# A two-layer streaming encoder step: layer one's mixing in three regions instead of two, the first with one token tile

## The chip, the core and the metric

The kernel runs on one core of one Trainium2 chip. The metric is the device time of one execution in microseconds (us); lower is better. Engines are named as in the profile: PE is TensorE (PEld its weight loads), DVE is VectorE, ACT is ScalarE, POOL is GpSimd, and SP is the engine whose queue issues most plain DMAs.

## What is computed

640 tokens of 1024 channels (512 of a prompt, 128 of 8 streams with 16 each) go through two layers, all in fp32. A layer first mixes tokens and then channels. The reference, cut to that:

```python
h = rmsnorm(x, ln1_w) * (1.0 + sc1) + sh1          # sh1, sc1, g1, sh2, sc2, g2 = silu(c) @ w_mod + b_mod
z, xbc, dt, lx, ly, g_ssd, g_lru = split(h @ w_in)
y_ssd = rmsnorm(ssd_scan(silu(conv(xbc)), softplus(dt + bias), ...) * silu(z), ssd_norm_w)
y_lru = rglru(conv(lx), ...) * gelu(ly)
merged = sigmoid(g_ssd) * (y_ssd @ w_br_ssd) + sigmoid(g_lru) * (y_lru @ w_br_lru)
x = x + g1 * (merged @ w_out)
h = rmsnorm(x, ln2_w) * (1.0 + sc2) + sh2
q = h @ wq                                          # 8 heads of 256
v1, i1 = top_k(q1 @ k1.T, 16); v2, i2 = top_k(q2 @ k2.T, 16)
sv, si = top_k(v1[:, None] + v2[None, :], 16)       # 16 of 256 sums, per head
e = i1[si // 16] * 128 + i2[si % 16]                # 8 x 16 = 128 experts of 16384 for each token
act = gelu(h . u[e]) * softmax(sv)
x = x + g2 * sum(act * v[e])
```

After the second layer a last RMSNorm follows. Scan states and convolution tails are outputs too. Both scans carry a state from each token to the next, so the mixing of a later tile needs that of the earlier ones.

## The kernel before

**Experts.** Tokens are in tiles of 128; 5 tiles a layer, 10 in all, numbered 0 to 9 (tile 4 and tile 9 hold the streams). Each token has 128 experts, so a tile has 128 *units*: for each, POOL issues an indirect DMA (L659) that gathers one expert row pair (u and v, 8 KB) for each of the 128 tokens, 1.05 MB, into one of 8 ring buffers. Then DVE multiplies u with the token's row `hrow` and sums (L1968), ACT applies gelu and the gate and builds a diagonal (L1428 to L1438), and PE multiplies the diagonal with v into PSUM (L1067). Two units are a *pair*; (t, p) is pair p (0 to 63) of tile t. A gather waits until PE has used the row pair of 8 units before.

**Regions.** The mixing runs in *regions* of one to three tiles. Each has stages, each stage some steps: norm (N1), X (the conv input of the SSD branch, 10 weight tiles), S (the SSD scan, 6 steps a token tile), Z (8 weight tiles), LX (8), LRU (8, and 8 small gate tiles), M (merge, 32), OUT (8) with the second norm (N2), and Q (16: queries, the scores and the choice of experts). A weight tile is 512 KB, and every region loads all 90 of its layer again through four slots `wslot` from SP's queue (L501). In `project` (L668) the weights are stationary and the activations of the region move: eight matmuls of 384 or 256 columns a weight tile. Before the change there are two regions a layer: region 0 mixes tiles 0 to 2, region 1 tiles 3 and 4; `CUT` says that the first gives out tiles 0 and 1 (M to Q), and the second tiles 2 to 4. Regions 2 and 3 are those of layer two.

**Modulation.** In region 0, 24 chunks of `w_mod` (2 MB each, L510) stream through the ring buffers too. A chunk is 16 short matmuls (L704), a copy by ACT (L1162), four small ones (L712) and an addition by DVE (L1561); `MOD_AT` puts each in a step of N1, X or Z to LX.

**Choosing.** The first tile of a region's output, `TILE0`, chooses its experts within the Q stage; its units run in two *passes* of four heads each, so that gathers can begin when four heads are chosen. The other tiles keep their best keys, and their choice (24 pieces on DVE) is spread over pairs from `choice_at` on. Chosen numbers go to `units` by 16 small DMAs a pass on SP's queue (`spread`, L592), for which the first gather waits.

**Order.** Nothing is scheduled at run time. `plan()` (L144) writes out a list of entries (a pair or none, and region steps), and every engine's program follows that list. The first region runs alone, until Q's step 14; then two pairs accompany each step. `window(pairs, steps, at, till)` spreads steps by their `SHARE` over given pairs. Layer two's first norm is split (`EARLY`): tiles 0 and 1 are done beside tile 2's last pairs.

```python
    window(first[:-2], steps_of(1)[:half[1]], 0, len(first) - 2)
    window(first[-2:] + pairs_of(2)[:12], steps_of(1)[half[1]:], 0, 12)
    window(pairs_of(2)[12:50], [], 0, 1)
    window(pairs_of(2)[50:], [(EARLY, i - BASE[EARLY]["X"]) for i in range(BASE[EARLY]["X"])], 1, 13)
    window(pairs_of(3, 4)[:124], steps_of(2)[:half[2]], 9, 124)
    window(pairs_of(3, 4)[124:] + pairs_of(5)[:12], steps_of(2)[half[2]:], 0, 14)
    last = TILE0[3]
    free = pairs_of(*range(5, last))[12:]
```

A wait is on a counter: `at(name, n, i)` is the value after item i of round n.

## Time and profile before

| | |
|---|---|
| median of 3 runs | 4477.21 us (4465.02 to 4480.32) |
| the profiled execution's own time | 4474.27 us |
| its span, first to last instruction | 4472.5 us |
| granted TensorE clock, mean | 0.803 of full speed |
| busy share of the span | PE 71%, DVE 63%, ACT 33%, POOL 33% |
| DMA moved | 1610.96 MB, mean 360 GB/s |
| first indirect gather issued | 622.7 us |

Where DVE begins pairs: (0,16) at 716.9 us, (2,9) at 1567.5, (3,11) at 1896.0, (5,12) at 2690.5. The windows further down are cut at such places. Stages of the regions begin, by the pair beside them, at: region 1 N1 (0,16), X (0,19), M (0,60), Q (1,42), ending at (2,9); region 2 X (3,11) 1896.0, S (3,23) 1980.9, Z (3,37) 2059.8, LRU (3,57), M (4,5) 2247.5, OUT (4,33) 2430.2, Q (4,43) 2495.7, ending (5,9) 2683.6; region 3 N1 (5,12) 2690.5, LRU (5,48) 2956.4, M (5,57) 3023.8, OUT (6,29) 3245.8. In region 0, which runs alone, X begins at 54.3, S at 141, Z at 194, LRU at 331, M at 398, OUT at 503; the first scores are there at 561.5.

How to read it: a busy share says how much of a stretch an engine worked, not that it set the pace. The columns of a table by windows give busy time and, in brackets, instructions; a fp32 matmul counts twice. The instruction count of POOL is the number of gathers issued.

### The profile page before, as it was taken

To read this page: it belongs to the slowest core of one execution; us is meant where nothing else is said; L and a number is where in the kernel's file an instruction comes from. 1 tells how busy PE (TensorE), PEld (TensorE's weight loads), DVE (VectorE), ACT (ScalarE), POOL (GpSimd) and SP (SyncE) were. 2 spreads that over 40 slices of the span, in tenths; PEclk is the share of its full clock that TensorE was granted. 3 is DMA by queue.
4 is the path that set the end of the run, shared out by engine and by line. 5 is a ranking of instruction groups with operands and counts; after the bars stand their busy time and mean duration, and the time that the engine had idled before them with its cause. 6 is when DMAs were issued, how large, how long until landed. Compare 5 with 4: busy or idle time off the path is not lost.

```text
span 4472.5 us, 62170 instructions
## 1 busy us (share of the span) xinstructions
PE 3195.3 (71%) x22770; PEld 1896.7 (42%) x22770; DVE 2828.3 (63%) x6601; ACT 1497.2 (33%) x4707; POOL 1455.9 (33%) x1298
## 2 busy tenths in 40 slices
PE   7899956888997644498988758879987444444443
PEld 4456844565554322254566535555544221111111
DVE  2422177875457977776754697875459885585554
ACT  2215114436223222444632325364232222232222
POOL 0000013322443344344433333323432444444342
PEclk9999977899998755599999878889998655555555
DMA  8343459999999999999999999989999899999997
GB/s 322 138 156 124 130 223 360 352 362 357 401 418 372 364 388 419 404 373 402 416 418 417 416 386 368 380 336 403 416 407 355 350 421 419 421 419 420 421 421 331
DMA packets 285244, 1610.96 MB, mean 360 GB/s; under 512 B 61786, under 2 KB 66704, under 8 KB 117900
## 3 DMA queue, kind: packets, MB, share of 16 engines
q0 software_dynamic: 184320, 1342.26, 73.5%
q1 hardware_dynamic: 80656, 256.81, 15.4%
q10 hardware_dynamic: 19964, 7.91, 0.6%
q8 instruction: 181, 2.97, 0.3%
q14 instruction: 123, 1.01, 0.1%
HBM read 1597.63 MB, written 7.91 MB: 359 GB/s over the span
## 4 chain that ended last, share of the span: by engine, by line
DMA 25%; PE 24%; DVE 20%; ACT 7%; issue 4%; POOL 2%; ACTq 0%; DVEq 0%; POOLq 0%; SPq 0%
DMA ring<-in_peer_uv,units 24%; PE psum L672 16%; DVE ring L1968 8%; PE psum L1067 5%; POOL ring L659 2%; DVE both L1830 1%; ACT diag L1438 1%; PE psum L1089 1%; DVE best L1836 1%; DVE best L1829 1%; DVE places L1829 1%; DVE best L1833 1%; DVE places L1836 1%; ACT L1320 1%; DVE best L1826 1%
## 5 line engine op out<-in xcount | busy, mean ns | idle before, releaser
L659 POOL DMA_INDIRECT ring<-in_peer_uv,units x1280 | 1452.7, 1135 | 2980.5 <-PE psum L1067 2135.7
L1968 DVE SCALAR_TENSOR_TENSOR ring<-ring,hrow 128x1024 f32<-128x1024 f32 x1280 | 1538.9, 1223 | 869.6 <-DMA ring<-in_peer_uv,units 811.7
L1067 PE MATMUL psum<-ring,diag 128*32 128x256 f32 x10240 | 922.5, 493 | 1021.2 <-ACT diag L1438 1020.9
L672 PE MATMUL psum<-hT,wslot 128*128 128x384 f32 (+1 forms) x4224 | 1249.6, 452 | 10.7 <-ACT hT L1153 3.1
L672 PEld LDWEIGHTS psum<-hT,wslot 128*128 128x128 f32 x4224 | 820.3, 198 | 418.5 <-issue 88.6
L1067 PEld LDWEIGHTS psum<-ring,diag 128*32 128x32 f32 x10240 | 327.5, 131 | 1547.3 <-ACT diag L1438 1207.7
L1428 ACT ACTIVATE gel<-hid 128x2 f32<-128x2 f32 x640 | 129.2, 202 | 1768.1 <-DVE ring L1968 1753.2
L672 PE MATMUL psum<-region,wslot 128*128 128x256 f32 (+1 forms) x1536 | 442.4, 442 | 4.7 <-ACT region L1326 3.6
L672 PEld LDWEIGHTS psum<-region,wslot 128*128 128x128 f32 x1536 | 290.7, 193 | 140.6 <-issue 26.0
L1438 ACT ACTIVATE diag<-pick,wgt 128x32 f32<-128x32 f32 x1280 | 331.7, 306 | 0.0
L1432 ACT ACTIVATE wgt<-gel,units 128x1 f32<-128x1 f32 x1280 | 307.3, 287 | 20.9
L1089 PE MATMUL psum<-ident,hT 128*32 128x128 f32 x3584 | 170.9, 352 | 123.0 <-ACT hrow L1457 115.6
L1089 PEld LDWEIGHTS psum<-ident,hT 128*32 128x32 f32 x3584 | 140.1, 144 | 168.8 <-issue 133.6
L1585 DVE SCALAR_TENSOR_TENSOR region<-region,vec 128x384 f32<-128x384 f32 (+1 forms) x144 | 81.0, 563 | 161.5 <-ACT region L1201 158.8
L1339 ACT ACTIVATE region<-psum 128x256 f32<-128x256 f32 (+1 forms) x64 | 27.8, 434 | 312.7 <-PE psum L672 312.7
L1968 DVE DVE_READ_ACCUMULATOR ring<-ring,hrow 128x1 f32 x1280 | 105.1, 82 | 0.0
L1428 ACT ACT_TABLE_LOAD x64 | 82.1, 1283 | 1.1
L1801 DVE SCALAR_TENSOR_TENSOR region<-region,psum 128x256 f32<-128x256 f32 (+1 forms) x32 | 15.6, 486 | 99.7 <-PE psum L672 99.7
L1725 DVE SCALAR_TENSOR_TENSOR region<-region,psum 128x384 f32<-128x384 f32 (+1 forms) x32 | 15.5, 486 | 90.8 <-ACT region L1283 90.8
L704 PE MATMUL psum<-ring,cT 128*32 128x512 f32 x384 | 47.9, 618 | 31.5 <-DMA ring<-in_w_modt 16.1
L1795 DVE SCALAR_TENSOR_TENSOR region<-region,psum 128x256 f32<-128x256 f32 (+1 forms) x32 | 15.6, 486 | 86.2 <-PE psum L672 49.5
L1162 ACT ACTIVATE region<-psum 128x512 f32<-128x512 f32 x24 | 14.3, 597 | 153.9 <-PE psum L712 141.8
(247 smaller groups left out, 2815.8 us busy)
## 6 DMA issues: line engine op xcount, KB each, us to landing
wslot<-in_w_tiles SPq DMA_DIRECT2D x360, 512.0 KB, 7.6
ring<-in_w_modt SPq DMA_DIRECT2D x24, 2048.0 KB, 9.1
ring<-in_peer_uv,units POOLq DMA_INDIRECT x1280, 14.1
wslot<-in_w_gate SPq DMA_DIRECT2D x32, 128.0 KB
region<-in_states_t SPq DMA_DIRECT2D x16, 256.0 KB, 10.9
region<-in_states_n SPq DMA_DIRECT2D x16, 256.0 KB, 11.3
out_new_ssd_sample<-region ACTq DMA_DIRECT2D x16, 256.0 KB, 17.5
xT<-in_x_t SPq DMA_DIRECT2D x1, 2560.0 KB, 9.4
```

The source lines that it names most:

```text
L659: pool.indirect_dma_start(ring[:, n, :], None, table, bass.IndirectOffsetOnAxis(ap=units[:, s % 2, block, 0, quad:quad + 1].bitcast(U32), ...
L672: last = pe.matmul(out, wslot[:, n % SLOTS, k * P:(k + 1) * P], src(k), start=k == 0, stop=k == KT - 1)
L704: last = pe.matmul(bank(5)[32 * q:32 * q + 32, :], cT[:, 2 * q + kk, :], w, start=kk == 0, stop=kk == 1)
L1067: last = pe.matmul(psum[c * BLOCK:(c + 1) * BLOCK, block % 2, block // 2 * 256:(block // 2 + 1) * 256], diag[:, n, :], ring[:, n, D + c * ...
L1089: last = pe.matmul(out[c * BLOCK:(c + 1) * BLOCK, :], v, ident[:], start=True, stop=True)
L1428: act.activation(gel[:, v], hid[:, v], ACT.Gelu_apprx_tanh).then_inc(E["gelu"], 1)
L1432: act.activation(wgt[:, c:c + 1], gel[:, c:c + 1], ACT.Copy, scale=units[:, s % 2, block, 1, quad + u:quad + u + 1])\
L1438: act.activation(diag[:, pick % RING, :], pick32[:], ACT.Copy, scale=wgt[:, pick % 16:pick % 16 + 1])\
L1585: st(dve.scalar_tensor_tensor(y, x[:, k:k + NY], w(k), y, ALU.mult, ALU.add))
L1829: st(dve.max_index(places[:, i, 0:8], vals[:, i, 0:8], src[:, i, :]))
L1836: st(dve.max_index(places[:, i, 8:16], vals[:, i, 8:16], work[:, i, :]))
L1968: dve.scalar_tensor_tensor(out=ring[:, n, 0:D], in0=ring[:, n, 0:D], scalar=1.0, in1=hrow[:, e % 2, :], op0=ALU.mult, op1=ALU.mult, accum_ ...
```

## The change

Layer one is cut into three regions, and tables by region (`LAYER`, `FIRST`, `COUNT`, `OUT_FIRST`, `OUT_COUNT`, `OPENS`, `CLOSES`) take the place of the formulas. Region 0 mixes and gives out tile 0; region 1 tiles 1 and 2; region 2 tiles 3 and 4; regions 3 and 4 are layer two's, as before. A middle region takes conv inputs (`carry`) and the LRU state (`hlast`) from the one before.

Region 0 has only 128 tokens, and there `project_rows` turns the roles about: the activations (128 x 128) are stationary, and two weight tiles, 256 columns, move. The result has tokens in its rows; ACT copies it to SBUF (`stage`), PE turns it back, one transpose a weight tile (`project_turned`). M merges in rows and turns the sum; only LRU's projections stay as they were, with 128 columns. Modulation moves to PSUM bank 2 with its chunks at Z, LX and LRU every second step.

Tile 1, the first of region 1's output, runs its experts in one pass. Pairs (0,16) to (0,62) accompany all of region 1, the next nine pairs nothing; region 2 lies beside (1,8) to (3,9), region 3 from (3,12) on, whose norm is no longer split. Tile 4's choice moves from 20 pairs before tile 3's start to 14 pairs after it.

```diff
-CUT = (2, 2)
+LAYER = (0, 0, 0, 1, 1)
+FIRST, COUNT = (0, 1, 3, 0, 3), (1, 2, 2, 3, 2)
+OUT_FIRST, OUT_COUNT = (0, 1, 3, 0, 2), (1, 2, 2, 2, 3)
+REGIONS = len(LAYER)
+OPENS, CLOSES = (0, 3), (2, 4)
...
-    b["Z"] = b["S"] + (19 if g == 0 else 15)
+    b["Z"] = b["S"] + (15 if r in CLOSES else 6 * COUNT[r] + 1)
...
-    b["OUT"] = b["M"] + 33
+    b["OUT"] = b["M"] + (33 if r else 18)
...
-MOD_AT = {**{c: c for c in range(4)}, **{BASE[0]["X"] + c: 4 + c for c in range(8)}, **{BASE[0]["Z"] + c: 12 + c for c in range(12)}}
+MOD_AT = {**{c: c for c in range(4)}, **{BASE[0]["X"] + c: 4 + c for c in range(8)},
+          **{BASE[0][name] + 2 * c: 4 * n + c for n, name in ((3, "Z"), (4, "LX"), (5, "LRU")) for c in range(4)}}
...
-    first = fresh + pairs_of(1)
-    window(first[:-2], steps_of(1)[:half[1]], 0, len(first) - 2)
-    window(first[-2:] + pairs_of(2)[:12], steps_of(1)[half[1]:], 0, 12)
-    window(pairs_of(2)[12:50], [], 0, 1)
-    window(pairs_of(2)[50:], [(EARLY, i - BASE[EARLY]["X"]) for i in range(BASE[EARLY]["X"])], 1, 13)
-    window(pairs_of(3, 4)[:124], steps_of(2)[:half[2]], 9, 124)
-    window(pairs_of(3, 4)[124:] + pairs_of(5)[:12], steps_of(2)[half[2]:], 0, 14)
-    last = TILE0[3]
+    window(fresh[:-1], steps_of(1), 0, len(fresh) - 1)
+    window(fresh[-1:] + pairs_of(1)[:8], [], 0, 1)
+    free = pairs_of(1, 2)[8:]
+    window(free[:-2], steps_of(2)[:half[2]], 0, len(free) - 2)
+    window(free[-2:] + pairs_of(3)[:12], steps_of(2)[half[2]:], 0, 12)
+    free = pairs_of(3, 4)[12:]
+    window(free[:-4], steps_of(3)[:half[3]], 0, len(free) - 4)
+    window(free[-4:] + pairs_of(5)[:12], steps_of(3)[half[3]:], 0, 14)
+    last = TILE0[4]
...
-    return PAIRS * (t - 1) + {1: 30, 3: 14, 4: -20, 6: 30, 8: 16, 9: 16}.get(t, 8)
+    return PAIRS * (t - 1) + {2: 14, 4: 14, 6: 30, 8: 16, 9: 16}[t]
...
-    return 2 if s in TILE0 else 1
+    return 2 if s in TILE0 and s != TILE0[1] else 1
...
+                def project_rows(n, src, out):
+                    ready(n)
+                    ready(n + 1)
+                    for k in range(KT):
+                        last = pe.matmul(out.rearrange("p (t c) -> p t c", t=2), src(k), wslot[:, n % SLOTS:n % SLOTS + 2, k * P:(k + 1) * P],
+                                         start=k == 0, stop=k == KT - 1)
+                    last.then_inc(projected, 2)
+                def project_turned(name, i, src, free):
+                    count = 16 if name == "Q" else 10 if name == "X" else 8
+                    for first in (0, 2) if i == 0 else (i + 2,):
+                        if first < count:
+                            project_rows(POS[0, name] + first, src, bank((TURNED[name] + first) // 2 % 2)[:, 0:2 * P])
+                    n = (TURNED[name] + i) // 2
+                    for half in range(2):
+                        pe.wait_ge(*free(i + half))
+                        pe.wait_ge(S["staged"], n + 1)
+                        pe.transpose(bank(3 + half)[:, 0:P], osb[:, n % 2, half * P:(half + 1) * P], ident[:]).then_inc(S["row_turned"], 1)
...
+                def stage(name, i):
+                    n = (TURNED[name] + i) // 2
+                    act.wait_ge(projected, POS[0, name] + i + 2)
+                    if n >= 2:
+                        act.wait_ge(S["row_turned"], 2 * n - 2)
+                    act.activation(osb[:, n % 2, :], bank(n % 2)[:, 0:2 * P], ACT.Copy).then_inc(S["staged"], 1)
```

How instructions stand in a row. First PE in region 0, at the end of the norm and in the X stage; before (`hT` is the normed input, the line with `ring,cT` a modulation chunk):

```order
L717 MATMUL psum<-wdt,hT 128x16 x24
L672 MATMUL psum<-hT,wslot 128x384 x8
L704 MATMUL psum<-ring,cT 32x512 x8
L672 MATMUL psum<-hT,wslot 128x384 x8
L704 MATMUL psum<-ring,cT 32x512 x8
L672 MATMUL psum<-hT,wslot 128x384 x8
```

and the same place of the change:

```order
L738 MATMUL psum<-wdt,hT 128x16 x8
L678 MATMUL psum<-wslot,hT 128x256 x16
L692 MATMUL psum<-ident,osb 128x128 x2
L721 MATMUL psum<-ring,cT 32x512 x16
L678 MATMUL psum<-wslot,hT 128x256 x8
L692 MATMUL psum<-ident,osb 128x128 x2
```

A set of eight now serves two weight tiles, with two transposes behind it, and two modulation chunks stand between sets where one stood.

Second PE in region 1's merge, before; L1067 is one pair of experts, L956 turns conv tails:

```order
L672 MATMUL psum<-region,wslot 128x384 x8
L1067 MATMUL psum<-ring,diag 32x256 x8
L672 MATMUL psum<-hT,wslot 128x384 x8
L956 MATMUL psum<-ident,tails 27x128 x4
L1067 MATMUL psum<-ring,diag 32x256 x8
L672 MATMUL psum<-region,wslot 128x384 x8
L1067 MATMUL psum<-ring,diag 32x256 x8
L672 MATMUL psum<-hT,wslot 128x384 x8
```

and the merge of the change's region 1; L1114 is the pair of experts:

```order
L670 MATMUL psum<-hT,wslot 128x256 x8
L1114 MATMUL psum<-ring,diag 32x256 x8
L670 MATMUL psum<-region,wslot 128x256 x8
L670 MATMUL psum<-hT,wslot 128x256 x8
L670 MATMUL psum<-region,wslot 128x256 x8
L1114 MATMUL psum<-ring,diag 32x256 x8
L670 MATMUL psum<-hT,wslot 128x256 x8
L670 MATMUL psum<-region,wslot 128x256 x8
L670 MATMUL psum<-hT,wslot 128x256 x8
L1114 MATMUL psum<-ring,diag 32x256 x8
```

One pair stood beside each weight tile of 384 columns; one now stands beside nearly three of 256.

Third SP's queue around the numbers of the first tile that region 1 gives out, before (tile 2, in two passes):

```order
L501 DMA wslot<-in_w_tiles 128x1024
L592 DMA units<-picked 32x2x16 x16
L501 DMA wslot<-in_w_tiles 128x1024 x3
L592 DMA units<-picked 32x2x16 x16
```

and of the change (tile 1, in one):

```order
L501 DMA wslot<-in_w_tiles 128x1024 x60
L590 DMA units<-picked 32x64 x16
L501 DMA wslot<-in_w_tiles 128x1024 x10
L540 DMA region<-in_states_t 128x512 x8
```

The 16 copies with tile 1's numbers come as one group of full width, behind the last weights of region 1, and the weights of region 2 follow.

## Rows read from the trace of the kernel before

**Rows 1.** The page: DMA by slices, queue q0, instruction groups.

```profile
DMA  8343459999999999999999999989999899999997
...
DMA packets 285244, 1610.96 MB, mean 360 GB/s; under 512 B 61786, under 2 KB 66704, under 8 KB 117900
...
q0 software_dynamic: 184320, 1342.26, 73.5%
...
L1968 DVE SCALAR_TENSOR_TENSOR ring<-ring,hrow 128x1024 f32<-128x1024 f32 x1280 | 1538.9, 1223 | 869.6 <-DMA ring<-in_peer_uv,units 811.7
...
L1968 DVE DVE_READ_ACCUMULATOR ring<-ring,hrow 128x1 f32 x1280 | 105.1, 82 | 0.0
L1428 ACT ACT_TABLE_LOAD x64 | 82.1, 1283 | 1.1
```

**Rows 2.** Table by windows, the run cut at landmarks.

```profile
core 0: us, PE busy (x) PEld busy (x) DVE busy (x) ACT busy (x) POOL busy (x), PEclk, DMA share, GB/s
0.00:622.70 622.70, 536.78 (x2533) 363.40 (x2533) 213.39 (x555) 158.45 (x278) 3.21 (x18) 0.94 0.46 166
622.70:716.90 94.20, 42.29 (x412) 24.55 (x416) 73.34 (x220) 26.25 (x94) 40.04 (x36) 0.64 0.98 391
716.90:1567.50 850.60, 701.59 (x4820) 426.07 (x4812) 589.39 (x1494) 316.01 (x997) 286.77 (x246) 0.88 0.95 372
1567.50:1896.00 328.50, 153.72 (x1556) 71.82 (x1556) 253.42 (x563) 103.85 (x390) 144.75 (x128) 0.56 0.99 409
1896.00:2690.50 794.50, 647.74 (x4550) 407.79 (x4554) 541.61 (x1186) 320.53 (x936) 309.05 (x257) 0.92 0.98 400
2690.50:4472.50 1782.00, 1113.12 (x8912) 603.09 (x8904) 1157.15 (x2590) 572.08 (x2015) 672.05 (x613) 0.72 0.97 394
3554.00:4440.00 886.00, 386.67 (x3798) 165.56 (x3798) 534.47 (x1035) 236.32 (x949) 369.81 (x353) 0.56 1.01 420
```

**Rows 3.** By windows, region 0: X, S, Z and LX, LRU, OUT, choosing.

```profile
54.30:141.00 86.70, 78.01 (x354) 42.43 (x354) 28.57 (x70) 22.73 (x50) 0.00 (x0) 0.97 0.69 256
141.00:194.00 53.00, 46.71 (x309) 24.87 (x309) 39.22 (x43) 11.39 (x21) 0.00 (x0) 0.87 0.00 1
194.00:331.00 137.00, 127.11 (x568) 70.37 (x569) 32.56 (x66) 25.33 (x54) 0.00 (x0) 0.99 0.48 179
331.00:398.00 67.00, 60.22 (x184) 36.02 (x183) 29.73 (x58) 59.40 (x74) 0.00 (x0) 0.95 0.32 99
503.00:561.50 58.50, 51.03 (x281) 44.20 (x282) 8.88 (x19) 11.70 (x24) 0.00 (x0) 0.91 0.35 108
561.50:622.70 61.20, 39.52 (x201) 34.68 (x199) 52.69 (x240) 6.15 (x13) 0.00 (x0) 0.86 0.30 90
```

**Rows 4.** By windows: region 2 S, M, Q; region 3 N1-LRU, LRU, M.

```profile
1980.90:2059.80 78.90, 62.17 (x616) 32.82 (x617) 71.11 (x100) 53.45 (x117) 48.18 (x31) 0.95 0.98 395
2247.50:2430.20 182.70, 155.61 (x1104) 114.83 (x1104) 84.86 (x153) 49.69 (x175) 63.57 (x56) 0.96 1.02 418
2495.70:2683.60 187.90, 119.53 (x936) 82.28 (x932) 160.05 (x524) 53.98 (x189) 68.44 (x61) 0.80 0.98 397
2690.50:3023.80 333.30, 270.19 (x2218) 188.55 (x2210) 259.17 (x575) 174.47 (x516) 111.38 (x93) 0.86 0.93 365
2956.40:3023.80 67.40, 52.96 (x362) 38.73 (x354) 52.70 (x148) 52.92 (x103) 22.06 (x19) 0.87 0.91 358
3023.80:3245.80 222.00, 217.78 (x1320) 119.64 (x1324) 108.52 (x200) 68.16 (x234) 85.12 (x72) 0.99 1.01 410
```

**Rows 5.** Timeline (start, us), region 0: two weight tiles; keys of two tiles.

```profile
561.35 7.07 PE L672 MATMUL psum<-hT,wslot 128*128 128x256 f32 x32
...
561.55 0.50 DVE L1826 MAX8 best<-psum 128x8 f32<-128x128 f32 x2 [21.46 <-PE psum L1010]
...
564.56 0.50 DVE L1826 MAX8 best<-psum 128x8 f32<-128x128 f32 x2
```

**Rows 6.** DMA issues, 400 to 500 us: KB, median us to landing.

```profile
wslot<-in_w_tiles SPq DMA_DIRECT2D x29, 512.0 KB, 3.6
```

More of the change, by code:

```diff
@@ L235, in same_group @@
 def same_group(s):
-    return s % NT not in (CUT[s // NT] - 1, NT - 1)
+    return s + 1 < TILES_E and s + 1 not in TILE0
 def within(s):
@@ L322, in at @@
         def at(name, n, i=0):
[L324 removed]
+            return n * PER[name] + i + 1 - (HALF.get(name, 0) if n else 0)
         xT = sb("xT", [P, KT, TT])
@@ L572, in weights @@
                             yield load(tile(l, TLY + j))
+                            if r == 0 and j == 1:
+                                mod_chunk(23)
                             yield load(a["w_gate"].rearrange("l k p c -> p (l k) c")[:, l * KT + j, :], 2 * P)
-                        for j in range(8):
+                        for j in range(8 if r else 4):
                             for first in (TGS, TBS, TGL, TBL):
-                                yield load(tile(l, first + j))
-                        if g == 0:
+                                for m in (j,) if r else (2 * j, 2 * j + 1):
+                                    yield load(tile(l, first + m))
+                        if r in OPENS:
                             keys(l)
@@ L947, in merge_stage @@
                         src = (normed(lay), lambda k: lay.xbc[:, k, :], normed(lay), lambda k: lay.lx[:, k, :])[q]
-                        project(POS[r, "M"] + i, src, bank(3 + q)[:, 0:lay.N])
+                        if r:
+                            project(POS[r, "M"] + i, src, bank(3 + q)[:, 0:lay.N])
+                        else:
+                            project_rows(POS[r, "M"] + 2 * i, src, bank(3 + q)[:, 0:2 * P])
+                    if r == 0 and 5 <= i < 18 and i % 4 == 1:
+                        j = i // 4 - 1
+                        pe.wait_ge(S["merged"], at("merged", 0, j))
+                        for h in range(2):
+                            last = pe.transpose(bank(1, 2)[:, (2 * j + h) * P:(2 * j + h + 1) * P], lay.mixed_rows[:, j, h * P:(h + 1) * P], ident[:])
+                        last.then_inc(S["mixed_turned"], 1)
                     if lay.sample and 2 <= i < 16 and i % 2 == 0:
@@ L1174, in fill @@
                     if not lay.sample:
+                        if not lay.opens:
+                            act.activation(x[:, 0:HIST], carry[:, j, :], ACT.Copy)
                         act.activation(x[:, HIST:lay.pad], o[:, 0:lay.N], ACT.Copy).then_inc(S["xfill"], 1)
@@ L1272, in ssd_stage @@
                 def ssd_stage(r, i):
-                    for u in range(COUNT[r % 2]):
+                    for u in range(COUNT[r]):
                         ssd_tile(r, u, i - 6 * u)
                 def z_stage(r, i):
-                    lay = G[r % 2]
+                    lay = G[r]
+                    if r == 0 and 0 <= i < 8 and i % 2 == 0:
+                        stage("Z", i)
                     if 1 <= i < 9:
                         j = i - 1
-                        act.wait_ge(projected, POS[r, "Z"] + j + 1)
+                        act.wait_ge(*landed(r, "Z", j))
                         if j >= 2:
@@ L1711, in ssd_stage @@
                 def ssd_stage(r, i):
-                    for u in range(COUNT[r % 2]):
+                    for u in range(COUNT[r]):
                         ssd_tile(r, u, i - 6 * u)
                 def z_stage(r, i):
-                    l, g = divmod(r, 2)
-                    lay = G[g]
+                    l = LAYER[r]
+                    lay = G[r]
                     if 1 <= i < 9:
@@ L1740, in lx_stage @@
                 def lx_stage(r, i):
-                    lay = G[r % 2]
-                    if i == 0 and not lay.sample:
+                    lay = G[r]
+                    if i == 0 and lay.opens:
                         dve.memset(lay.lpad[:, :, 0:HIST], 0.0).then_inc(S["zeroed"], 1)
@@ L1764, in lru_stage @@
                             st(dve.memset(a0, 0.0))
+                            settle()
+                        elif not lay.opens:
+                            st(dve.scalar_tensor_tensor(X[:, 0:1], A[:, 0:1], hlast[:, k:k + 1], X[:, 0:1], ALU.mult, ALU.add))
                             settle()
```

352 lines of the change are left out of this document (187 added, 165 removed).

## Prediction, made before the changed kernel had run

> **What bounds the kernel now.** I read four views in this order. The page first: the gathers of expert rows (queue q0) move 1342 of the 1611 MB, and in the 40 slices the DMA engines are at 9 tenths almost everywhere from slice 7 on, but at 3 to 5 tenths in slices 2 to 6 [rows 1]. Then the run cut at landmarks [rows 2]: no gather is issued in the first 622.7 us, in which DMA is busy 0.46; from there on it is busy 0.95 to 0.99. With nothing but experts (3554 to 4440) it moves 420 GB/s and issues 353 gathers in 886 us, 2.51 us each, **5.0 us a pair**. So there are two ways to gain, an earlier first gather and fewer idle moments later, and one way to lose: every stretch in which the layer work beside the gathers takes longer than the gathers. Third, region 0 by stages [rows 3]: TensorE is busy 0.87 or more of each stage shown, except the last, in which VectorE chooses experts (52.7 of 61.2). Fourth, later stages [rows 4] and single costs [rows 5].
>
> The time is a chain: first gather, then 1280 gathers with what delays them. I add it in six terms, each ended by the same pair of gathers, written (tile, pair). Before: first gather 622.7; (0,16) at 716.9; (3,11) at 1896.0; (5,12) at 2690.5; then 1782.0 to the end [rows 2].
>
> **Term 1, the first gather: 622.7 to 390.** Region 0 now carries 128 tokens, not 384.
> X stage: by bytes. Until its last weights land 33.6 MB must come (x 2.6, twelve modulation chunks 25.2, ten tiles 5.2, small ones 0.6): 80 us at 420 GB/s from about 9, so 89, and the scan starts at 96 (now 141).
> Scan (S): 53.0 us for three tiles [rows 3], 17.7 for one: 114.
> Z and LX: 137.0 now. A set of eight matmuls of 256 columns takes 3.5 us (7.07 for two, [rows 5]) and now serves two weight tiles: 8 sets 28 us, 16 turns and sums 8, eight modulation chunks at 3.9 (from the 137.0: less 16 sets of 384 columns at 5.3 and 8 sums of 0.7, over 12 chunks) 31. Sum 67: 181.
> LRU: 67.0 now, ScalarE busy 59.4 [rows 3]. A load of an activation table takes 1.28 us [rows 1] and each of the eight steps has three, 31 us that fewer tokens don't shorten; the rest shrinks to some 25. 56: 237.
> Merge: 16 sets are 56 us of TensorE, but two 512 KB tiles must land per set. One lands 3.6 us after its issue with the engines otherwise idle [rows 6], two 4.9; with four slots that makes (4.9 + 3.5) / 2 = 4.2 a set. 60 after the first ones: 297.
> Output, norm, first scores: 58.5 now; four sets at 4.2 for eight at 3.5, a shorter norm: 43, so 340. Four heads of choosing: 61.2 less the second tile's keys, 4 x 3.0 [rows 5]: 49, so **390** (370 to 415).
>
> **Term 2, (0,16): 91 for 94.2.** Here VectorE chooses heads 5 to 8 for one tile and not two, but DMA is at 0.98 [rows 2]; 91: 481.
>
> **Term 3, region 1 beside 47 pairs: 555.** This is the dear one. Before, region 1's work lay beside some 120 pairs. Now the planner puts all of it (tiles 1 and 2, and their choosing) between (0,16) and (0,63). Gathers and weights are 147 MB there, 350 us; the engines need more. By stages, TensorE at full clock, a pair of experts costing TensorE 1.4 us (222.0 us less 32 sets of 5.3, over 36 pairs, [rows 4]) and VectorE 2.6 (1223 + 82 ns, twice, [rows 1]): norm 16; X 10 x 3.5 + 17 = 52; scan 2 x 17.7 + 4 x 2.6 less overlap = 44; Z and LX 16 x 3.5 + 3 + 7 x 1.4 + 9 = 78; LRU 67.4 with 9 pairs and ScalarE 52.9 [rows 4], five pairs fewer: 60; merge 32 x 3.5 + 12 x 1.4 = 129; output and norm 8 x 3.5 + 7 + 11 = 46; choosing, from VectorE's 160.1 for 30 pairs [rows 4] less 20 x 2.6 and with the wait for the first scores: 130. Together **555**. TensorE alone would want 450, the lower bound; 10% over the sum, 610, the upper. I take the sum because the same working gives 216 to 225 for the measured 222.0.
> Then the handover. Tile 1 is in one pass, so its first gather waits for all eight heads and for 16 small copies on SP's queue, some 13 us, and 8 more until rows land: 21, for pairs that would have followed at 5. Then eight pairs at 5.0: **61**, to (1,8): 1097.
>
> **Term 4, region 2 beside tiles 1 and 2, to (3,12): 847.** The nearest rows are region 3 of before, which also has the streams: norm to LRU 333.3 us beside 45 pairs with DMA at 0.93 [rows 4]; now 55 pairs, of which the 23 idle us take some: 369. Merge, 256 columns for 384: 182.7 for 28 pairs, DMA at 1.02; 32 pairs 203. Output 12 pairs 72. Choosing for two tiles beside 30 pairs 187.9, three more pairs 15. Sum 847: 1944. Bounds 820 (all 132 pairs and 60 MB at 420 GB/s is 801) and 870.
>
> **Term 5, layer two's first region, to (5,12): 818.** Now 794.5 from (3,11), so 787 from (3,12) [rows 2]. Two things move into it: its norm, of which tiles 0 and 1 had been done in tile 2's free stretch (+9 beyond the gathers of its three pairs), and the choosing for tile 4, 20 pairs before tile 3's start until now and then 14 pairs into it: about 44 us of VectorE. In the scan VectorE is busy 71.1 of 78.9 us [rows 4], so what falls there shows: +17; four pairs fewer beside stages that TensorE binds: +5. 818: 2762. Bounds 790 and 840.
>
> **Term 6: 1782.0.** From (5,12) plan, code and layout are those of before.
>
> **Sum:** 390 + 91 + 555 + 61 + 847 + 818 + 1782 = 4544, against 4472.5: +71.5. Put otherwise: the first gather comes 233 earlier, and until (5,12) the way is 304 longer. The profiled execution's own time is 4474.27, 1.8 over its span and 2.9 under the median of 4477.21, so I forecast 4544 + 1.8 + 2.9, **4549 us**, 1.6% slower.
> A second working by bytes: 1611 + 48 (one more pass over a layer's 90 tiles and 8 small ones) are 1659 MB, 3950 us at 420. Idle DMA: 154 before the first gather (336 now), 221 in term 3 and its handover, 219 elsewhere: 4544.
> The Trainium skill (DMA: Bandwidth & Descriptors, Specifications) gives a limit of about 358 GB/s for HBM per core. The trace has 420 over 886 us [rows 2], so the measured rate decides; by the page the extra 48 MB would cost 134 us and not 114, 20 more.
>
> **Rivals.**
> *A, on the other side: region 1 packs tightly.* If stages overlap across their bounds (VectorE finishing the scan while TensorE projects), term 3 falls towards TensorE's 450 and the time to 4444, faster. For it: TensorE is busy 217.8 of 222.0 in the merge [rows 4]. Against it: scan, norm, LRU and choosing are chains on other engines; in 54.3 to 561.5 nothing else ran and TensorE still idled in the scan and the LRU [rows 3], and in 716.9 to 1567.5 its clock was 0.88 [rows 2]. It decides from 470: below, faster by over 0.3%; 470 to 497, no change. Chance 0.19.
> *B: region 0 runs thin and slow.* Sets of 128 stationary tokens wait for weights, the granted clock falls to 1.2 GHz, and half of the 41 sets cost 3.5 us more, or loads take longer than 3.6: first gather 450, total 4609. Against it: 0.94 over the first 622.7 us [rows 2], and the gaps I foresee are under a microsecond. Chance 0.10. The Trainium skill (TensorE: Matmul & The Clock Gate, HAM oscillation) warns of just this: thin matmuls with waits for data between them fall back to half clock. By it all 41 sets at half clock would add 144 us, and the total would be 4693. The trace agrees in small: the clock is 0.87 in the scan of region 0, where TensorE waits most, and 0.97 to 0.99 in the stages around it [rows 3].
> *C: the gain of term 1 arrives whole and terms 4 and 5 cost nothing* (their choosing hides): 4544 - 46 = 4498 + 4.7, 4503. It is slower still, and within the forecast's own range.
>
> **Numbers.** Forecast with C 0.71, A 0.19, B 0.10. A measurement here tells from no change what is over about 0.3%, 13 us: faster means under 4464. A gives 0.11 faster and 0.08 no change; the forecast's lower end touches no change with 0.02. Faster 0.11, same 0.10, slower 0.79. Range: term bounds are -20/+25, -60/+55, -27/+23, -28/+22, which don't fall together; with the nearer part of A and of B: 4474 to 4608.
>
> **What will show it.** First indirect gather near 390; no modulation chunk waited for after the X stage. (0,16) to (0,63) near 555 us with DMA share about 0.6 and TensorE over 0.8: that one number decides the sign. A gap of 13 us on POOL before tile 1's first gather. (3,12) to (5,12) longer than 787, VectorE at 0.9 or more in its scan. From (5,12) 1782 within a few us; if not, my claim of an unchanged rest is wrong. I am wrong altogether if region 1 takes under 470, or if the first gather comes before 340.

## The result, and the profile after

The changed kernel takes **4593.45 us** (median of 4 runs, 4589.3 to 4599.1), the kernel before 4476.92 beside it: ratio **1.0266**, 95% interval 1.0244 to 1.0288. It is slower, on the side forecast (4549, range 4474 to 4608), and by 44 us more than forecast. The profiled execution has a span of 4591.1 us.

The page of the changed kernel, in the parts that answer to [rows 1]:

```profile
DMA  9665877866999999988999999989999899999998
...
DMA packets 299369, 1659.36 MB, mean 361 GB/s; under 512 B 63354, under 2 KB 69296, under 8 KB 132012
...
q0 software_dynamic: 184320, 1342.26, 72.1%
...
L2042 DVE SCALAR_TENSOR_TENSOR ring<-ring,hrow 128x1024 f32<-128x1024 f32 x1280 | 1539.2, 1223 | 908.5 <-DMA ring<-in_peer_uv,units 860.9
```

48 MB more are moved, all of them weights; the gathers' 1342.26 MB and the 1223 ns of a dot product are those of before. The low digits of the DMA row now stand in slices 2 to 10 (there 2 to 6).

Second the run cut at the six terms, term 3 in two rows (columns as in [rows 2]; POOL's count is gathers and a few other instructions):

```profile
0.00:415.10 415.10, 306.47 (x1703) 221.15 (x1703) 121.11 (x435) 124.79 (x284) 3.19 (x18) 0.88 0.67 249
415.10:503.30 88.20, 34.46 (x382) 16.80 (x386) 65.99 (x172) 26.30 (x95) 42.10 (x37) 0.58 1.01 415
503.30:1053.70 550.40, 461.81 (x2984) 356.53 (x2976) 316.90 (x843) 206.49 (x531) 96.58 (x92) 0.92 0.73 268
1053.70:1111.90 58.20, 16.93 (x138) 5.54 (x142) 22.90 (x38) 11.87 (x50) 21.90 (x22) 0.50 0.79 323
1111.90:1962.20 850.30, 624.68 (x4800) 429.19 (x4796) 588.41 (x1411) 325.30 (x1047) 297.76 (x262) 0.85 0.98 392
1962.20:2807.40 845.20, 676.82 (x4777) 426.80 (x4773) 588.11 (x1326) 333.02 (x956) 297.57 (x256) 0.89 0.94 376
2807.40:4591.10 1783.70, 1116.37 (x8912) 602.69 (x8904) 1156.84 (x2590) 571.66 (x2015) 670.38 (x613) 0.71 0.97 393
```

The third row is the change in small: 550 us in which TensorE is busy 462 and DMA only 0.73 of the time. Where the time went is seen from the landmarks, by the start of a pair on VectorE:

| until | before | after | after less before |
|---|---|---|---|
| first gather | 622.7 | 415.1 | -207.6 |
| (0,16) | 716.9 | 503.3 | -213.6 |
| (1,8) | 1133.9 | 1111.9 | -22.0 |
| (3,11) | 1896.0 | 1959.9 | +63.9 |
| (3,12) | 1918.6 | 1962.2 | +43.6 |
| (5,12) | 2690.5 | 2807.4 | +116.9 |
| end of the span | 4472.5 | 4591.1 | +118.6 |

The first gather comes 208 us earlier. Region 1 and the handover, 56 pairs, take 192 of them back. How the other 139 us until (5,12) divide depends on the mark: 86 for region 2 and 53 for the first region of layer two if the cut is at (3,11), 66 and 73 if it is at (3,12), since in the kernel before VectorE took 22.6 us for that one pair. From (5,12) on both kernels take the same time to 2 us.

### The profile page after: what moved, and what is told of

The parts are those of the page before. It is cut to its first block, busy times and chain, and to the rows that moved or that the text cites. A ratio compares the mean times of both kernels' runs of the same rounds, so it can differ in the third digit from the quotient of the medians.

```text
span 4591.1 us, 64823 instructions
## 1 busy us (share of the span) xinstructions
PE 3237.5 (71%) x23676; PEld 2058.7 (45%) x23676; DVE 2860.3 (62%) x6811; ACT 1599.4 (35%) x4976; POOL 1429.5 (31%) x1298
## 3 DMA queue, kind: packets, MB, share of 16 engines
q0 software_dynamic: 184320, 1342.26, 72.1%
## 4 chain that ended last, share of the span: by engine, by line
DMA 27%; PE 17%; DVE 17%; ACT 6%; issue 4%; POOL 2%; SPq 0%; ACTq 0%; DVEq 0%; POOLq 0%
DMA ring<-in_peer_uv,units 26%; PE psum L670 11%; DVE ring L2042 7%; PE psum L1114 4%; POOL ring L657 2%; DVE both L1905 1%; ACT diag L1509 1%; PE psum L1136 1%; DVE best L1911 1%; DVE best L1904 1%; DVE both L1951 1%; DMA region<-in_states_n 1%; DVE partf L1953 1%; DVE both L1947 1%; DVE best L1908 0%
## 5 line engine op out<-in xcount | busy, mean ns | idle before, releaser
L657 POOL DMA_INDIRECT ring<-in_peer_uv,units x1280 | 1426.3, 1114 | 3125.5 <-PE psum L1114 2414.9
L2042 DVE SCALAR_TENSOR_TENSOR ring<-ring,hrow 128x1024 f32<-128x1024 f32 x1280 | 1539.2, 1223 | 908.5 <-DMA ring<-in_peer_uv,units 860.9
L1114 PE MATMUL psum<-ring,diag 128*32 128x256 f32 x10240 | 906.0, 485 | 1013.2 <-ACT diag L1509 980.2
L670 PE MATMUL psum<-hT,wslot 128*128 128x256 f32 (+2 forms) x4352 | 1153.2, 421 | 31.7 <-DVE region L1798 13.4
L1114 PEld LDWEIGHTS psum<-ring,diag 128*32 128x32 f32 x10240 | 320.6, 129 | 1518.5 <-ACT diag L1509 1152.3
L670 PEld LDWEIGHTS psum<-hT,wslot 128*128 128x128 f32 x4352 | 838.1, 199 | 337.3 <-issue 88.2
L670 PE MATMUL psum<-region,wslot 128*128 128x256 f32 (+1 forms) x1536 | 408.1, 420 | 5.6 <-ACT region L1387 4.0
L1656 DVE SCALAR_TENSOR_TENSOR region<-region,vec 128x280 f32<-128x280 f32 (+3 forms) x180 | 89.1, 495 | 163.8 <-ACT region L1256 160.2
L678 PE MATMUL psum<-wslot,hT 128*128 128x256 f32 x464 | 120.9, 421 | 18.1 <-DMA wslot<-in_w_tiles 17.0
L678 PEld LDWEIGHTS psum<-wslot,hT 128*128 128x128 f32 x464 | 96.8, 214 | 43.6 <-issue 27.7
L1876 DVE SCALAR_TENSOR_TENSOR region<-region,psum 128x256 f32<-128x256 f32 (+1 forms) x36 | 16.1, 449 | 100.0 <-PE psum L670 67.4
L721 PE MATMUL psum<-ring,cT 128*32 128x512 f32 x384 | 57.3, 722 | 23.7 <-DMA ring<-in_w_modt 17.7
L1796 DVE SCALAR_TENSOR_TENSOR region<-region,psum 128x256 f32<-128x256 f32 (+2 forms) x40 | 16.8, 419 | 88.7 <-ACT region L1342 88.1
```

What stands on the lines that cost most here:

```text
L657: pool.indirect_dma_start(ring[:, n, :], None, table, bass.IndirectOffsetOnAxis(ap=units[:, s % 2, block, 0, quad:quad + 1].bitcast(U32), ...
L670: last = pe.matmul(out, wslot[:, n % SLOTS, k * P:(k + 1) * P], src(k), start=k == 0, stop=k == KT - 1)
L678: last = pe.matmul(out.rearrange("p (t c) -> p t c", t=2), src(k), wslot[:, n % SLOTS:n % SLOTS + 2, k * P:(k + 1) * P], start=k == 0, sto ...
L721: last = pe.matmul(bank(2)[32 * q:32 * q + 32, :], cT[:, 2 * q + kk, :], w, start=kk == 0, stop=kk == 1)
L1114: last = pe.matmul(psum[c * BLOCK:(c + 1) * BLOCK, block % 2, block // 2 * 256:(block // 2 + 1) * 256], diag[:, n, :], ring[:, n, D + c * ...
L1656: st(dve.scalar_tensor_tensor(y, x[:, k:k + NY], w(k), y, ALU.mult, ALU.add))
```

## The experiments

All times by stage are from one profiled execution of each kernel; ratios are to the kernel before, with 95% intervals. How far a stage varies by itself can be read from region 0: in the eight profiles of the changed kernel and its variants that leave region 0 alone, the first gather comes between 411.0 and 417.0 us. Differences of a few us are within that. The theory that I brought: region 1 costs 550 us because engines, TensorE first, cannot do it faster; neither its bytes nor its waits for them matter. The rival: the additional pass over the weights, 48 MB or 114 us at 420 GB/s, is the loss. The sum seems to speak for the rival, since the kernel became 118.6 us longer.

**Region 1 with few bytes.** All instructions stay, each load brings an eighth.

```diff
 def load(src, size=D):
     nonlocal n
+    if LOADS <= n < 2 * LOADS:
+        size = min(size, P)
+        src = src[:, 0:size]
```

> The changed kernel, but each weight load of region 1 brings only the first 128 of its 1024 columns (left out: seven eighths of region 1's weights; the old contents of the slots are multiplied in their place, all instructions stay). 42 MB fewer. My theory (engines bind beside the 47 pairs, bytes do not): (0,16) to (0,63) stays at 535 to 550, ratio 1.023 to 1.027. Rival (the additional pass over the weights is the loss, by bytes): 100 us fewer at 420 GB/s, 450 for (0,16) to (0,63), ratio 1.004.

Ratio 1.0254 (1.0237 to 1.0271), span 4591.2. The same stretch, (0,16) to (0,63):

```profile
506.00:1056.00 550.00, 464.00 (x2984) 358.48 (x2976) 314.86 (x836) 205.59 (x529) 96.20 (x92) 0.92 0.54 195
```

The pair (0,63) begins at 1058.6, 552.6 after (0,16), where it took 550.4. DMA falls from 0.73 to 0.54 and no other column moves by more than 1%. 42 MB less are worth nothing here: the rival falls, and with it the reading that the balance of bytes had offered.

**Region 1 with half of its products.** The counterpart.

```diff
 def project(n, src, out):
     ready(n)
-    for k in range(KT):
+    for k in range(0, KT, 2 if LOADS <= n < 2 * LOADS else 1):
-        last = pe.matmul(out, wslot[:, n % SLOTS, k * P:(k + 1) * P], src(k), start=k == 0, stop=k == KT - 1)
+        last = pe.matmul(out, wslot[:, n % SLOTS, k * P:(k + 1) * P], src(k), start=k == 0, stop=k >= KT - (2 if LOADS <= n < 2 * LOADS else 1))
```

> The changed kernel, but every weight tile of region 1 is multiplied over four of its eight row blocks only (left out: half of region 1's projections; weights, gathers and all other work stay). My theory (TensorE binds most stages beside the 47 pairs): of its 462 us of busy time in (0,16) to (0,63) some 98 x 1.75 = 170 go, and 110 to 140 of them show, since the norm, the scan, LRU and the choosing (242 us together) wait for other engines: 550 falls to 410 to 440, ratio 0.995 to 1.002. Rival (waits between engines, not TensorE's work, make the 550): it falls by under 50, ratio over 1.015.

Ratio 1.0135 (1.0113 to 1.0157), span 4538.1; (0,16) to (0,63) 488.5 us, 62 less. That lies between what the two expected, 110 to 140 and under 50, and nearer to the rival. The row of the stretch:

```profile
503.00:991.50 488.50, 331.62 (x2252) 228.34 (x2244) 316.40 (x843) 206.10 (x531) 99.13 (x92) 0.85 0.78 302
```

and the view of waits for TensorE in it (us in total, times, longest):

```profile
PE psum L670 <- DMA wslot<-in_w_tiles: 33.9, 32, 1.8
PE psum L1114 <- ACT diag L1509: 31.0, 7, 10.0
PE psum L1136 <- ACT hrow L1528: 23.6, 4, 16.4
PE psum L670 <- ACT region L1387: 10.9, 5, 5.7
PE psum L956 <- ACT region L1382: 10.2, 5, 3.4
```

and the same view of the changed kernel in its own stretch:

```profile
PE psum L1136 <- ACT hrow L1528: 21.6, 4, 16.4
PE psum L1114 <- ACT diag L1509: 19.8, 5, 7.2
PE psum L670 <- ACT region L1387: 6.9, 4, 4.0
...
PE psum L956 <- ACT region L1382: 3.0, 4, 1.3
...
PE psum L670 <- DMA wslot<-in_w_tiles: 2.3, 1, 2.3
```

TensorE's busy time fell by 130 us, not the 170 of my sum; the granted clock of the stretch fell too, from 0.92 to 0.85, and no run parts the two. Of the 130, 32 came back as waits for weights (33.9 for 2.3), and 24 as longer waits for ScalarE in the four rows that both have. So TensorE does bind, but less than half of what its work lost shows in the time.

**Both together.** The diffs of the two experiments in one kernel.

> The changed kernel with both cuts in region 1: half of its projections and only an eighth of the bytes of its weights (left out: both). With the half projections alone (0,16) to (0,63) took 488.5 us and TensorE waited 34 us for weights there, with the few bytes alone 550. Theory (TensorE binds first, and the 512 KB loads stand right behind it as the next bound): the 34 us go too, (0,16) to (0,63) 450 to 460. Rival (behind TensorE stand chains on VectorE and ScalarE, and the waits for weights only fill their gaps): 480 or more.

(0,16) to (0,63):

```profile
501.60:960.80 459.20, 326.39 (x2252) 227.91 (x2244) 316.22 (x843) 206.45 (x531) 98.94 (x92) 0.84 0.64 234
```

459.2, as the theory said. Ratio 1.0062 (1.0048 to 1.0076); the median of its runs, 4501.5, lies 16 us over the profiled one, so only the stretch is read here. Most of the 16 lie behind it: from (0,63) to the end this profile has 3522.5 us, the changed kernel's 3537.4. The order in region 1 is now measured: with all products it takes 550 us and the bytes are worth nothing; with half of them 488, and then the 42 MB are worth 29 us; without both 459. In those 459 us TensorE is still busy for 326 and waits for ScalarE most. They are times with half of the products left, so they are not what loads or chains would need alone.

**Two passes for tile 1.** The handover undone.

```diff
-    window(fresh[:-1], steps_of(1), 0, len(fresh) - 1)
-    window(fresh[-1:] + pairs_of(1)[:8], [], 0, 1)
-    free = pairs_of(1, 2)[8:]
+    window(fresh[:-2], steps_of(1)[:half[1]], 0, len(fresh) - 2)
+    window(fresh[-2:] + pairs_of(1)[:12], steps_of(1)[half[1]:], 0, 12)
+    free = pairs_of(1, 2)[12:]
...
-    return 2 if s in TILE0 and s != TILE0[1] else 1
+    return 2 if s in TILE0 else 1
```

> The changed kernel with tile 1 in two passes, as the first tile of the other regions, and region 1's last 8 steps beside (0,62) to (1,11). My theory (the handover idles 21 us and the choosing has only few gathers beside it): from (0,16) to (1,12) 581 instead of 629, region 2 as long as before less its four pairs, ratio 1.016 to 1.018. Rival (region 2 starts later and has four pairs fewer beside stages that the engines bind, so it gives the time back): (1,12) comes 45 earlier but (3,12) only 10 to 20, ratio 1.022 to 1.024.

Ratio 1.0188 (1.0154 to 1.0221), span 4569.1. What POOL waited for, from (0,16) to (1,8), in the changed kernel:

```profile
POOL ring L657 <- PE psum L1114: 400.1, 52, 19.6
POOL ring L657 <- DMA units<-picked: 69.7, 1, 69.7
```

and in this one, from 900 us until (1,12):

```profile
POOL ring L657 <- PE psum L1114: 110.1, 21, 14.3
POOL ring L657 <- DMA units<-picked: 33.2, 1, 33.2
```

The wait for tile 1's numbers was 69.7 us, not the 13 that I had named: POOL issues up to eight units ahead of VectorE, so tile 0's last gather was out at 995, when 58 of the choosing's 135 us were still to come. With two passes it is 33.2. From (0,16) to (1,12) it is 598.1 us for 632.0, 34 less and not 48, and region 2 gives a part back: (1,12) to (3,12) 841.7 for 826.9, since it has four pairs fewer to lie beside. Net, from (0,16) to (3,12), 19 us. So the first theory was right that the handover costs time, but the rival's 10 to 20 us for (3,12) came true, and the ratio lies between the two.

**The choice of tile 4, on its own, in the kernel before.**

```diff
-    return PAIRS * (t - 1) + {1: 30, 3: 14, 4: -20, 6: 30, 8: 16, 9: 16}.get(t, 8)
+    return PAIRS * (t - 1) + {1: 30, 3: 14, 4: 14, 6: 30, 8: 16, 9: 16}.get(t, 8)
```

> The kernel before with one part of the change alone: tile 4's choice 14 pairs into tile 3 instead of 20 pairs before its start. Theory (VectorE in the scan): the scan of region 2 grows from 78.9 to about 95, tile 2's end gets shorter by at most 5; (3,11) to (5,12) 794.5 to 810; ratio 1.003. Rival (the choice is hidden behind gathers in both places): ratio 1.000, and then the unsplit norm and fewer pairs carry the loss of term 5.

Ratio 1.0076 (1.0055 to 1.0098), span 4502.3: more than twice what I had expected. (3,11) to (5,12) is 830.9 for 794.5, **+36**. The conv inputs (X) and the scan of that region:

```profile
1893.10:1989.70 96.60, 82.03 (x456) 46.66 (x456) 73.19 (x169) 35.93 (x112) 29.05 (x27) 0.85 0.87 333
1989.70:2088.80 99.10, 73.46 (x577) 39.93 (x579) 94.16 (x169) 53.03 (x114) 34.71 (x26) 0.76 0.75 285
```

The scan row answers to the first of [rows 4]: 99.1 us for 78.9, VectorE busy 94.2 for 71.1, DMA 0.75 for 0.98. X takes 96.6 for 84.9. All stages behind them are within 4 us of before. One row of TensorE's waits in the scan, before and in this run (us in total, times, longest):

```profile
PE psum L818 <- DVE region L1670: 2.5, 3, 1.1
```

```profile
PE psum L818 <- DVE region L1670: 11.0, 3, 6.7
```

TensorE is idle for 9 us more of the scan. It is also busy for 11 us more, 73.5 for 62.2, with fewer instructions and a granted clock of 0.76 for 0.95. So the 20 us are the waits of a chain that the pieces hold up, and slower products behind them; no run parts the two.

**The norm not split, on its own, in the kernel before.**

```diff
-EARLY = 2
+EARLY = 99
...
-    window(pairs_of(2)[50:], [(EARLY, i - BASE[EARLY]["X"]) for i in range(BASE[EARLY]["X"])], 1, 13)
+    window(pairs_of(2)[50:], [], 1, 13)
```

> The kernel before with the other part of the change alone: layer two's first norm not split, all three tiles of it beside tile 3's first pairs, nothing beside tile 2's last ones. Of the 53 us that (3,11) to (5,12) grew in the change, the choice alone gave 36. Theory: the rest is the norm: 794.5 to 806 to 814, ratio 1.002 to 1.004. Rival (the norm is hidden, and the rest is that fewer pairs stand beside region 3): under 5 us, ratio 1.000.

Ratio 1.0009 (0.9998 to 1.0020): no difference. (3,9) to (5,12) is 813.3 for 808.8, +4.5, against 9 of my sum; from (3,11), the stretch of the expectation, it is 794.7 for 794.5. The rival was right; the norm is hidden, nearly all of it.

**The choice later, in the changed kernel.**

```diff
-    return PAIRS * (t - 1) + {2: 14, 4: 14, 6: 30, 8: 16, 9: 16}[t]
+    return PAIRS * (t - 1) + {2: 14, 4: 30, 6: 30, 8: 16, 9: 16}[t]
```

> The changed kernel, with tile 4's choice begun 30 pairs into tile 3 instead of 14, so it falls beside Z and LX of region 3 and not beside the scan. My theory (term 5 is long because VectorE is the late engine in the scan): the scan's 100.0 us fall to about 86, Z and LX grow by under 5, (3,12) to (5,12) falls from 845 to 830, ratio to the kernel before 1.023. Rival (the 44 us of VectorE cost the same wherever they stand, or the unsplit norm is the cause): 845 stays, ratio 1.026 to 1.027.

Ratio 1.0245 (1.0228 to 1.0262), span 4584.3, but (3,12) to (5,12) is 841.2 for 845.2, only 4 less; the rest of the difference is region 0, 4.1 us faster at the first gather, and the end. Region 3's X, scan, and Z with LX, first of the changed kernel, then of this one:

```profile
1985.80:2076.10 90.30, 82.12 (x513) 46.19 (x513) 75.15 (x174) 35.69 (x109) 28.39 (x27) 0.90 0.85 324
2076.10:2176.10 100.00, 75.20 (x652) 42.09 (x649) 87.35 (x151) 50.26 (x108) 37.92 (x27) 0.77 0.78 298
2176.10:2297.50 121.40, 115.46 (x707) 62.46 (x705) 77.25 (x136) 46.31 (x148) 41.83 (x38) 0.99 0.97 383
```

```profile
1987.30:2075.80 88.50, 80.98 (x500) 46.56 (x500) 54.51 (x110) 35.48 (x106) 27.46 (x25) 0.90 0.84 318
2075.80:2176.70 100.90, 75.65 (x668) 41.08 (x665) 89.32 (x159) 51.26 (x113) 42.47 (x29) 0.79 0.79 308
2176.70:2298.00 121.30, 115.35 (x707) 62.75 (x705) 97.80 (x205) 46.93 (x148) 44.12 (x38) 0.99 0.97 379
```

My expectation fell, and the rows say why. The scan, pairs (3,27) to (3,39), still holds ten of the pieces where it held thirteen, and with them as much of VectorE's work as before (89.3 for 87.4); it is as long. But X lost 20.6 us of VectorE's work and became 1.8 us shorter, and Z with LX took 20.6 more of it and became no longer. So in this kernel the pieces are all but free there, and dear in the scan.

**The choice rests in the scan.** This tests that reading.

```diff
-        if t < TILES_E and same_group(t - 1) and 0 <= PAIRS * s + p - choice_at(t) <= 28:
-            return t, PAIRS * s + p - choice_at(t)
+        if t < TILES_E and same_group(t - 1):
+            n = PAIRS * s + p - choice_at(t)
+            if t == 4 and n >= 13:
+                n = n - 13 if n >= 26 else -1
+            if 0 <= n <= 28:
+                return t, n
```

> The changed kernel, with tile 4's choice begun at pair 14 of tile 3 as before, but resting through the 13 pairs of region 3's scan: 13 pieces beside X, the other 15 beside Z and LX. Theory now (pieces are free beside X, Z and LX, where TensorE binds, and dear in the scan alone, whichever pieces they are): scan 100.0 to about 82, X and Z with LX as measured, (3,12) to (5,12) 845 to 828, ratio 1.0225. Rival (the scan is longer for its clock or for having 13 pairs and a full VectorE in any case): scan 95 or more, ratio 1.025 or more.

Ratio 1.0234 (1.0210 to 1.0257), span 4579.0; (3,12) to (5,12) 832.8, 12.4 less. X, scan, Z with LX:

```profile
1986.00:2073.80 87.80, 79.62 (x514) 44.35 (x514) 75.13 (x174) 35.65 (x109) 28.45 (x27) 0.93 0.88 334
2073.80:2161.90 88.10, 69.77 (x652) 38.29 (x649) 69.04 (x96) 50.16 (x108) 41.29 (x27) 0.85 0.87 341
2161.90:2285.80 123.90, 116.48 (x707) 63.31 (x705) 94.61 (x192) 45.32 (x147) 44.37 (x38) 0.97 0.95 370
```

The scan falls from 100.0 to 88.1, two thirds of the way that I expected, and between what the two said (82, and 95 or more); the sign is the theory's. The 17 us of pieces that left the scan cost 2.5 beside Z and LX. Nine us against the 78.9 of before stay in a scan without any piece, at the same busy time of VectorE (69.0, there 71.1). The trace has a candidate that I had not priced. Tile 3 is now the first of its region's output and so runs in two passes, where it ran in one. `hrow` is filled once for each block of tokens and pass, every 8 pairs for every 16 before. PE turns the block of `hT`, ACT copies it, and the next half waits for that copy. From (3,11) to (5,12), before and in the changed kernel:

```profile
PE psum L1089 <- ACT hrow L1457: 7.9, 1, 7.9
```

```profile
PE psum L1136 <- ACT hrow L1528: 24.4, 6, 6.4
```

In this run's scan TensorE waits so for 8.9 us, in the scan of before not at all. No run takes these fillings away, so that they are the nine us is not shown.

**Region 0 with few bytes.**

```diff
 def load(src, size=D):
     nonlocal n
+    if SLOTS <= n < LOADS:
+        size = min(size, P)
+        src = src[:, 0:size]
```

> The changed kernel, but each weight load of region 0 after the first four brings only 128 of 1024 columns (left out: seven eighths of region 0's weights, old contents are multiplied in their place). Theory (the 25 us by which the first gather came later than worked out are waits for weights and the half clock that they leave behind): X ends 10 earlier, LX and merge lose their waits, 16 merge sets at 3.6 instead of 4.4; first gather 415 to 375 to 385, ratio 1.018 to 1.020. Rival (chunks of modulation and chains on VectorE and ScalarE set the stages): first gather 400 or later, ratio over 1.023.

Ratio 1.0198 (1.0173 to 1.0222), span 4556.4; first gather at 382.5 for 415.1, 32.6 earlier. The sets with stationary activations in the table of groups of that stretch (busy us, mean ns; idle us before them and what ended most of it), first of the changed kernel, then of this one:

```profile
L678 PE MATMUL psum<-wslot,hT 128*128 128x256 f32 x464 | 120.9, 421 | 18.1 <-DMA wslot<-in_w_tiles 17.0 <-ACT region L1387 0.9
L678 PE MATMUL psum<-wslot,region 128*128 128x256 f32 x192 | 44.0, 383 | 11.1 <-DMA wslot<-in_w_tiles 10.0 <-ACT region L1387 0.6 <-ACT region L1404 0.5
```

```profile
L681 PE MATMUL psum<-wslot,hT 128*128 128x256 f32 x464 | 112.4, 399 | 6.3 <-DMA wslot<-in_w_tiles 5.4 <-ACT region L1390 0.9
L681 PE MATMUL psum<-wslot,region 128*128 128x256 f32 x192 | 43.5, 381 | 1.1 <-ACT region L1390 0.6 <-ACT region L1407 0.5
```

Waits for weights fall from 27.0 us to 5.4. The sets themselves are busy 9.0 us less, 112.4 + 43.5 for 120.9 + 44.0: some sets that follow a longer wait take nearly twice their time. Two of LX, and a set of the merge behind a short wait, in the changed kernel's timeline of TensorE; then the same two of LX in this run's:

```profile
170.18 6.63 PE L678 MATMUL psum<-wslot,hT 128*128 128x256 f32 x16 [3.13 <-DMA wslot<-in_w_tiles]
190.91 6.51 PE L678 MATMUL psum<-wslot,hT 128*128 128x256 f32 x16 [4.26 <-DMA wslot<-in_w_tiles]
265.85 3.69 PE L678 MATMUL psum<-wslot,region 128*128 128x256 f32 x16 [0.61 <-DMA wslot<-in_w_tiles]
```

```profile
160.96 3.69 PE L681 MATMUL psum<-wslot,hT 128*128 128x256 f32 x16 [1.22 <-DMA wslot<-in_w_tiles]
176.54 3.69 PE L681 MATMUL psum<-wslot,hT 128*128 128x256 f32 x16 [2.06 <-DMA wslot<-in_w_tiles]
```

21.6 + 9.0 are 30.6 of the 32.6 us. In the merge the waits for weights are 0.6 us a set on average. The theory holds for the total, for Z with LX (14.3 us shorter) and for the merge (12.6). It fails for X: the scan begins at 107.1 for 110.3, 3 us earlier and not 10. What TensorE waits for in the X stage of the changed kernel (43.0 to 110.3):

```profile
PE psum L733 <- DVE modE L1632: 7.5, 4, 3.5
PE psum L721 <- ACT region L1207: 5.2, 7, 0.7
PE psum L678 <- DMA wslot<-in_w_tiles: 2.9, 1, 2.9
```

With few bytes the three are 7.4, 5.2 and 0.4. The first two are steps of the modulation chunks, and there the rival was right.

**Both mends in one kernel**: two passes for tile 1, and the resting choice.

> The changed kernel with both mends: tile 1 in two passes (alone 22 us to 27 us) and tile 4's choice resting in the scan (alone 11 us). Theory (they act at different places, and no gather waits for both): they add up, 4591 less 34 to 38, 4553 to 4560, ratio 1.015 to 1.018; still slower than the kernel before, since the 550 us of region 1 stay. Rival (one covers the other): 4565 or more.

Ratio 1.0183 (1.0166 to 1.0200), span 4549.9, 41 us under the changed kernel; by medians 4556.6 for 4593.45, 37 under. From (0,16) to (5,12) it takes 2269.7 for 2304.1, 34 less, where two passes alone gave 18 and the resting choice 11. So neither covers the other; the 5 us over their sum are within what stages vary by. Still the kernel before is 1.8% faster, and nothing I ran points to a version with three regions that beats it: region 1's rows say that it needs TensorE for 462 us beside gathers that need half of that. Spreading more of region 1 than its last steps over further pairs is not tried.

## Why the prediction was right, and where its terms were off

The direction and the mechanism were right, and the time lies in the range; the sum was 47 us short of the span, 4544 for 4591.1. Nearly all of that is in terms 1 and 5. By its own terms, predicted and measured:

| term | predicted | measured |
|---|---|---|
| 1, first gather | 390 (370 to 415) | 415.1 |
| 2, (0,16) | 91 | 88.2 |
| 3, region 1 beside 47 pairs | 555 (450 to 610) | 550.4 |
| 3, handover | 61 | 58.2 |
| 4, to (3,12) | 847 (820 to 870) | 850.3 |
| 5, to (5,12) | 818 (790 to 840) | 845.2 |
| 6, the rest | 1782 | 1783.7 |

**Term 3** carried the sign, and it held. Its stages were predicted at 16, 52, 44, 78, 60, 129, 46 and 130 and measured at 11.8, 54.9, 41.4, 77.0, 43.7, 135.9, 50.5 and 135.2. The LRU was over-charged by 16, merge, output and choosing under-charged by 17, so the sum was better than its parts. What the prediction gave for taking the sum, that the same working yields 216 to 225 for a measured 222.0, was no test: the 1.4 us of a pair were taken from that row. Of its two signs TensorE's share came (0.84), and DMA's was 0.73 for 0.6. The handover's sum was right by luck as well: I had priced the gap of POOL at 13 us, it was 69.7, but most of it lies before (0,63) and was in the 130 us for the choosing. Undoing the single pass gave 19 us.

**Term 1** was 25 short, and the run of region 0 with few bytes shows how much hangs on weights that come late there, 32.6 us. By stages, predicted and measured: X until the scan 96 and 110.3, scan 17.7 and 17.8, Z with LX 67 and 77.8, LRU 56 and 45.3, merge 60 and 73.4, output until the first scores 43 and 41.7, choosing 49 and 48.8. LRU and merge were near in their sum alone, which is luck. Two steps failed. One is "8 sets 28 us" in Z and LX, and likewise the merge: I let TensorE's work and the stream of weights run each by itself. They take turns: with four slots a set must end before the two tiles of the next but one are ordered, in Z and LX behind 2 MB chunks on the same queue. The few bytes gave 27 us back in these stages. The other is "by bytes" in the X stage. The engines moved 373 GB/s there, not the 420 of my step, but bytes were not what X waited for: with seven eighths less of six of its ten weight tiles it was 3 us shorter, and TensorE waited for no modulation chunk in it. It waited 12.7 us for VectorE's and ScalarE's steps of the modulation, which the step has at nothing; no run takes those away. The row of X:

```profile
43.00:110.30 67.30, 51.15 (x283) 31.90 (x283) 17.20 (x69) 17.53 (x55) 0.00 (x0) 0.83 0.94 373
```

For the merge alone I had worked the turns out, at 4.2 a set, but charged 60 us for its 16 sets.

**Rival B**, thin sets at half clock, was wrong in size. The granted clock up to the first gather was 0.88 (the first row by terms above), for 0.94 before [rows 2]. The 41 sets were busy 164.9 us; at 3.62 us, a merge set that waited for nothing, they would be 148. So the lower clock cost some 16 us in them, of which 9 went with the waits for weights. The Trainium skill (TensorE: Matmul & The Clock Gate, HAM oscillation) has the direction right for thin matmuls between waits; the prediction's 144 us, by all 41 sets at half clock, did not come.

**Term 5** was 27 short, and is the one I had sized worst. I began from 787 for the stretch from (3,12), taking 7.5 us for one pair; the pair takes 22.6, so that stretch was 771.9. From (3,11) it grew from 794.5 to 847.5, +53, where my additions were 17 (choice), 9 (norm) and 5 (fewer pairs). Measured alone: the choice 36, the norm 4.5. The issue of the gathers, from (3,9) to (5,12), gives the same three numbers: 54, 36 and 4.5. The choice's step failed for a reason that the rows had hinted at: the scan had VectorE busy 71.1 of 78.9 us, and I let 44 us of pieces spill over only where VectorE's time was full. But the scan goes from engine to engine, and TensorE waited longer for VectorE in it, and its clock fell, while VectorE still had gaps. Some 12 us of the 53 are in neither part alone. They may be the same as the nine us by which the scan without pieces is longer than that of before. Two things would fit both, and no run shows either: that fewer pairs stand beside region 3, and that tile 3 now runs in two passes, with 24.4 us of waits for `hrow` where there were 7.9. The second was in my sum at nothing.

**Terms 2, 4 and 6** were within 4 us. Term 4 is the best confirmed working: rows of another region with the same stages, corrected for the number of pairs beside them. By TensorE's first sets its parts are about 371, 205, 76 and 198, for 369, 203, 72 and 203.

**The second working by bytes**: 1659 MB at 420 GB/s are 3950 us, and 641 us of idle DMA, for the 594 that I had set, make the 4591; before it was 3836 and 637. So the kernel became longer by nearly the time of its additional bytes, and yet taking 42 of the 48 MB away changed nothing. That the two nearly agree says nothing of the cause. The balance of bytes is a true sum and no cause: the idle time of DMA is what gives way. The 358 GB/s that the Trainium skill (DMA: Bandwidth & Descriptors, Specifications) gives as the limit of a core did not bind in the trace of before [rows 2], nor here, where the term to (0,16) moves 415; this kernel runs on one core alone.

**Rival A** (region 1 packs to 450) came true in nothing: the two runs that got towards 450 had to leave out half of the products. Nor did rival C: terms 4 and 5 were both dearer than their gathers.
